# A first pair of the feed-forward block held back into a fifth seven-product block of w_down

## The chip, the cores and the metric

One NeuronCore of a Trainium2 chip runs the whole program. The metric is the device time of one execution in microseconds (us); for each kernel several executions are timed and the median is given. One more execution is profiled: it gives the trace from which all rows below are read, and a span, from its first to its last instruction. The engines are PE (TensorE, matmuls; its weight loads, PEld, run beside them), DVE (VectorE), ACT (ScalarE), POOL (GpSimd) and SP (SyncE, which here issues the loads of weights).

## The reference, cut to what matters

```python
def _swiglu(h, w_gu, w_down):
    g, u = jnp.split(h @ w_gu, 2, axis=-1)
    return (jax.nn.silu(g) * u) @ w_down

def _trunk(x, ...):
    for i in range(DEPTH):                      # DEPTH = 2
        h = _rmsnorm(x, norm_mix_g[i])
        x = x + (mlstm mixer if i == 0 else gla mixer)(h)
        h = _rmsnorm(x, norm_ffn_g[i])
        x = x + _swiglu(h, ffn_w_gu[i], ffn_w_down[i])
    return _rmsnorm(x, norm_final_g)
```

All is float32. Both request groups (512 and 256 tokens) are taken together, so x has T = 768 tokens by 1,024 features; the inner width DFF is 2,816. The change touches `_swiglu` alone.

## The kernel before

**Layout.** Activations lie with features on the 128 partitions: `xT` has 8 chunks of 128 features by 768 tokens, and tokens are taken in two halves of 384. A float32 product is made of three matmuls: each operand is cast to a high part (`w_hi`, `h_hi`, by ACT) and DVE or POOL subtract that from the operand for the low part (`w_lo`, `h_lo`); then hi*hi + hi*lo + lo*hi. Each matmul is 128 x 128 by 128 x 384.

**Weight tiles.** Weights arrive in tiles 256 columns wide in two slots s = 0, 1. A pair q is the two tiles (q, 0) and (q, 1). A tile gives 2 x 2 results (256 outputs = two blocks of 128, by two token halves); they go to four PSUM banks per slot, and these four results are called groups g = 0..3 (g // 2 is the token half).

**Plain tile** (`tile_seq`): each group takes k chunks x 3 matmuls. With 8 chunks that is 96 matmuls in a tile, with 4 chunks 48, with 2 chunks 24.

**Seven-product tile** (`fast_tile`, with `fast_work`, `fast_sums`, `fast_low`, `fast_high` on the other engines): Strassen's scheme in Winograd's form over the 2 x 2 blocks of the tile, 7 products in place of 8. For a gate or up tile that is 7 x 4 chunks x 3 = 84 matmuls (plain: 96), for a down tile with 4 chunks 7 x 2 x 3 = 42 (plain: 48). The price is work on the other engines: four sums over weight blocks for each tile (`fast_sums`, three of them at once, and one behind `fast_low` 1), sums over the activations (T1..T4, 1,536 elements a partition for the gate and up tiles, 768 for the down tiles), and the combination of the products: ACT copies partial results out of PSUM (`p1`, `u1`, `p5`, `u2`; semaphore `p_copied`), DVE adds.

**The feed-forward of a layer, in order.** The 2,816 inner columns are 11 groups of 256 (`GROUPS`), each with a gate tile and an up tile. Group 0 is plain (`first_pair`, pair `PGU`, 8 chunks). Groups 1 to 10 are seven-product tiles. A group gives 2 chunks of the inner activation. w_down runs over blocks of such chunks, four tiles m = 0..3 each (1,024 outputs):

- group 0 alone: a plain block of 2 chunks right behind `PGU` (two pairs at `PDN`, 4 x 24 = 96 matmuls);
- groups 1-2, 3-4, 5-6, 7-8: four seven-product blocks of 4 chunks (4 x 42 = 168 matmuls each), each between the gate and up tiles of two later groups (`fast_order`);
- groups 9-10: a plain block of 4 chunks at the end (two pairs at `PLAST`, 4 x 48 = 192 matmuls).

Every down tile is added to the residual `xT` by DVE.

**Around the first fast tile.** `first_pair` on DVE: products of gate and up for two groups g (`times`), four sums over the normed activations h (T1..T4, 1,536 elements each), the low parts of these and of the plain block. `first_operands` on ACT makes the high parts of the first fast tile. On every engine the instructions run in the written order. In `fast_work` ACT does, in this order: copy `p1`, `fast_high(t+1, 0)`, `(t+1, 1)`, copy `u1`, `fast_high(t+1, 2)`, copy `p5`, ... and `fast_high(t+1, 2)` waits for the three weight sums of tile t+1, which DVE makes at the start of `fast_work(t)`. PE's sixth product of tile t waits for the copy `p5`.

**Behind the last block.** Each group of the last 16 (n = 0..15) goes: DVE adds the bank to `xT`, ACT squares the result (`squares`), POOL adds the square to `sq_sum`. Between these stand the splits of the next tiles. In layer 0, DVE's order near the end is: residual of n = 12, low part of the next layer's first weight tile (first half; it needs ACT's cast, which stands behind ACT's square of n = 11), residual of n = 13, second half of the low part, residual of n = 14, norm (`last_pair`). PE, behind group n = 14, makes the column sum of the squares of half 0, which needs POOL's add of n = 13. ACT, behind its square of n = 14, loads the table for log and exp and makes 1/rms; DVE, ACT and POOL then make the first chunk of normed activations, and PE starts the next layer with it. In layer 1 (`final_pair`) DVE does the residuals of n = 8..11, then 12 scalings into `y_fin`, then the residuals of n = 12..15; PE's column sums (`token_sums`) need the square of n = 13, and the transposes of the output follow.

**POOL** clears `g_hi`, `g_lo` and `w_a2_raw` (which share memory with `ax0`..`ax3`) in layer 0 once the last up tile's first product is done.

Of the kernel before, what the change touches and what calls it, by code (L numbers as in the profile page):

```python
# [19 lines left out]
F32 = mybir.dt.float32  # L20
# [4 lines left out]
P = 128  # L25
# [18 lines left out]
BLOCKS = 6  # L44
PAIRS = 8 + GROUPS + 2 * BLOCKS
PQ, PK, PVAL, PO, POUT = 0, 1, 2, 4, 6
PGU, PDN, PFAST, PLAST = 8, 9, 11, PAIRS - 2
# [16 lines left out]
NA = BLOCKS - 2  # L64
B11, T1, B21, T2, T3, T4, B22 = range(7)
OPERAND = (B11, B21, T2, T1, T3, B22, T4)
PLAIN_LAST = {0: 1, 3: 2, 2: 3, 1: 4}
# [53 lines left out]
def build(nc, x_prompt, x_sample, norm_mix_g, norm_ffn_g, norm_final_g,  # L121
# [8 lines left out]
    with ExitStack() as ctx:  # L130
# [130 lines left out]
        def w_source(s, j, nk=4):  # L261

            return (w_block(s, 0, 0, nk), w_block(s, 0, 1, nk), s_tmp1[:, 0:nk, :], w_block(s, 1, 0, nk),
                    s_tmp0[:, 0:nk, :], w_block(s, 0, 0, nk), w_block(s, 1, 1, nk))[j]
# [17 lines left out]
        a_first = ((ax0, ax1), (ax2, ax3))  # L282

        def a_part(part, k, b):


            if b == 0:
                return a_first[part][k][:, :, :].rearrange("p c t -> p (c t)")
            return y_parts[:, 2 * (k // 2) + part, (2 + k % 2) * T:(3 + k % 2) * T]
# [7 lines left out]
        pair_of = (at, sg)  # L297
# [66 lines left out]
        def _(sp):  # L364
# [48 lines left out]
            for L in range(2):  # L413
# [66 lines left out]
        def _(pe):  # L480
# [22 lines left out]
            def a_of(b):  # L503
                return (lambda k: a_part(0, k, b)), (lambda k: a_part(1, k, b))
# [426 lines left out]
            for L in range(2):  # L931
# [124 lines left out]
                def a_first_before(half):  # L1056
                    def before(k):
                        pe.wait_ge(a_ready, 4 + 10 * L + 2 * half + k + 1)
                    return before

                def a_last_before(half):
                    def before(k):
                        pe.wait_ge(a_ready, 4 + 10 * L + (6 if k < 2 else 6 + PLAIN_LAST[k % 2 + 2 * half]))
                    return before

                q = q0 + PDN
# [7 lines left out]
                tile_begin(q, 0)  # L1074
                for half in range(2):
                    for last in side_by_side([of_tile(0, 2 * half + c) for c in range(2)], a_of(BLOCKS - 1), half, 4,
                                             a_last_before(half)):
                        last.then_inc(mm_done[0], 1)
                tile_seq(q, 1, a_of(BLOCKS - 1), 4)
                tile_seq(q + 1, 0, a_of(BLOCKS - 1), 4)  # L1080
                if L == 0:
                    tile_seq(q + 1, 1, a_of(BLOCKS - 1), 4, hook={2: lambda: first_sum(q0 + PLAST + 1, e + 2)})
                else:
                    tile_seq(q + 1, 1, a_of(BLOCKS - 1), 4)
# [29 lines left out]
        def _(act):  # L1114
# [31 lines left out]
            def fast_high(L, t, j):  # L1146
# [15 lines left out]
                nc.scalar.copy(unit(w_hi, j, nk), w_source(s, j, nk)).then_inc(op_hi if j < 6 else w_hi_ready, 1)  # L1162

            def a_high(src, k, b, cols, done, at_least):

                act.wait_ge(done, at_least)
                nc.scalar.copy(a_part(0, k, b)[:, cols], src).then_inc(a_hi_done, 1)
# [4 lines left out]
            def fast_work(L, t):  # L1172
# [9 lines left out]
                middle = kind == "up" and i % 2 == 0 and more  # L1182
                opens = kind == "gate" and i % 2 == 1 and i > 1
                n_sum = 4 * (NA * L + i // 2 - 1)
# [32 lines left out]
                if not more:  # L1217
                    split(q + 1, 0, nb=4)
# [4 lines left out]
                if after_gate:  # L1223
                    act.wait_ge(c_out, 3 * g_u + 3)
                    nc.scalar.activation(g_at[:, 2:4, :], g_at[:, 2:4, :], ACT.Silu).then_inc(s_act, 1)
                if opens:
# [19 lines left out]
                else:  # L1246
                    last_pair_parts(L, u, q, s)

            def last_rows_high():

                for r in range(2):
# [1384 lines left out]
```

## Time and profile before

| | us |
|---|---|
| median of 3 executions | 1744.02 (1743.03 to 1746.45) |
| the profiled execution's own time | 1744.98 |
| its span | 1743.2 |
| PE busy in it | 1707.3 (98%), 10,042 matmuls |
| DVE busy | 1165.4 (67%) |
| ACT busy | 834.0 (48%) |
| POOL busy | 229.5 (13%) |
| granted TensorE clock, mean | 0.998 of full speed |
| chain that ended last, by engine | PE 79%, DVE 14%, ACT 3% |

The busy time of an engine is a sum over the span; which engine sets the time of a stage is read from the rows where an engine's idle time ends, and from the starts of consecutive stages. Rows of the timeline have the start in us, the duration in us, the engine, the line, the operation, output and input, a count (x2: two instructions merged), and in square brackets the idle time before it with what ended it.

### The profile page before, as it was taken

To read this page: it belongs to the slowest core of one execution; us is meant where nothing else is said; L and a number is where in the kernel's file an instruction comes from. 1 tells how busy PE (TensorE), PEld (TensorE's weight loads), DVE (VectorE), ACT (ScalarE), POOL (GpSimd) and SP (SyncE) were. 2 spreads that over 40 slices of the span, in tenths; PEclk is the share of its full clock that TensorE was granted. 3 is DMA by queue.
4 is the path that set the end of the run, shared out by engine and by line. 5 is a ranking of instruction groups with operands and counts; after the bars stand their busy time and mean duration, and the time that the engine had idled before them with its cause. 6 is when DMAs were issued, how large, how long until landed. Compare 5 with 4: busy or idle time off the path is not lost.

```text
span 1743.2 us, 26390 instructions
## 1 busy us (share of the span) xinstructions
PE 1707.3 (98%) x10042; PEld 1665.6 (96%) x10042; DVE 1165.4 (67%) x2122; ACT 834.0 (48%) x1574; POOL 229.5 (13%) x253
## 2 busy tenths in 40 slices
PE   7999999999999999999999999999999999999998
PEld 6999888999999999999989999999999999999998
DVE  6142455448789898989561366632888888888875
ACT  5223455324455555555442346741445555555553
POOL 4000021360000000000230014425300000000003
PEclk9999999999999999999999999999999999999999
DMA  5320001411213131212232100041031121212112
GB/s 171 121 73 25 25 25 49 148 37 61 73 49 98 49 97 49 97 49 85 90 121 73 49 25 25 25 163 55 19 103 61 61 85 61 85 61 85 59 63 85
DMA packets 108940, 123.75 MB, mean 71 GB/s; under 512 B 4720, under 2 KB 105136, under 8 KB 108560
## 3 DMA queue, kind: packets, MB, share of 16 engines
q1 hardware_dynamic: 107760, 122.00, 21.3%
q8 instruction: 81, 1.33, 0.3%
q14 instruction: 43, 0.35, 0.1%
q10 hardware_dynamic: 1056, 0.07, 0.0%
HBM read 112.62 MB, written 9.44 MB: 70 GB/s over the span
## 4 chain that ended last, share of the span: by engine, by line
PE 79%; DVE 14%; ACT 3%; issue 2%; DMA 1%; POOL 0%; SPq 0%; DVEq 0%; ACTq 0%; POOLq 0%
PE bank L482 78%; DVE xT L1783 4%; DVE w_lo L1741 3%; DVE raw L1725 1%; DVE s_tmp L1728 1%; DVE qkv L1950 1%; DVE s_tmp L1722 1%; DVE xT L1968 1%; DVE w_lo L1699 1%; ACT w_hi L1120 1%; DMA raw<-in_mlstm_w_out_dram 0%; ACT u_five L1222 0%; DVE raw L1746 0%; DVE w_lo L1705 0%; DMA xs<-in_x_prompt_dram 0%
## 5 line engine op out<-in xcount | busy, mean ns | idle before, releaser
L482 PE MATMUL bank<-y_parts,w_hi 128*128 128x384 f32 x1920 | 494.8, 339 | 5.0 <-DVE w_lo L1699 3.3
L482 PE MATMUL bank<-h_hi,w_hi 128*128 128x384 f32 x1280 | 438.6, 343 | 4.5 <-DVE w_lo L1705 1.8
L482 PE MATMUL bank<-h_lo,w_hi 128*128 128x384 f32 x1280 | 432.2, 338 | 0.0
L482 PE MATMUL bank<-h_hi,w_lo 128*128 128x384 f32 x1280 | 431.9, 337 | 0.0
L482 PEld LDWEIGHTS bank<-y_parts,w_hi 128*128 128x128 f32 x1920 | 347.1, 188 | 8.6 <-DVE w_lo L1699 3.9
L482 PE MATMUL bank<-y_parts,w_lo 128*128 128x384 f32 x960 | 323.4, 337 | 0.0
L1162 ACT CAST w_hi<-raw 128x512 fp32r<-128x512 f32 (+1 forms) x360 | 188.9, 526 | 137.8 <-PE bank L482 137.6
L482 PEld LDWEIGHTS bank<-h_hi,w_hi 128*128 128x128 f32 x1280 | 240.6, 188 | 14.6 <-POOL h_lo L2499 3.5
L1741 DVE TENSOR_TENSOR w_lo<-raw,w_hi 128x512 fp32r<-128x512 f32 (+1 forms) x360 | 201.0, 568 | 62.9 <-ACT w_hi L1162 61.9
L482 PEld LDWEIGHTS bank<-h_lo,w_hi 128*128 128x128 f32 x1280 | 240.7, 188 | 1.2 <-issue 0.2
L482 PEld LDWEIGHTS bank<-h_hi,w_lo 128*128 128x128 f32 x1280 | 240.6, 188 | 0.6
L482 PEld LDWEIGHTS bank<-y_parts,w_lo 128*128 128x128 f32 x960 | 180.4, 188 | 0.0
L1699 DVE TENSOR_TENSOR w_lo<-raw,w_hi 128x2048 fp32r<-128x2048 f32 (+2 forms) x40 | 73.1, 1828 | 118.7 <-ACT w_hi L1120 118.5
L482 PE MATMUL bank<-ax,w_hi 128*128 128x384 f32 x512 | 131.4, 338 | 1.1
L482 PE MATMUL bank<-w_hi,h_lo 128*128 128x256 f32 x384 | 107.3, 279 | 0.0
L482 PE MATMUL bank<-w_hi,h_hi 128*128 128x256 f32 x384 | 107.2, 279 | 0.0
L482 PE MATMUL bank<-w_lo,h_hi 128*128 128x256 f32 x384 | 107.2, 279 | 0.0
L1968 DVE TENSOR_TENSOR xT<-xT,bank 128x384 f32<-128x384 f32 x96 | 53.0, 552 | 78.1 <-PE bank L482 73.6
L1120 ACT CAST w_hi<-raw 128x2048 fp32r<-128x2048 f32 (+2 forms) x43 | 64.8, 1506 | 72.9 <-PE bank L482 60.2
L482 PEld LDWEIGHTS bank<-ax,w_hi 128*128 128x128 f32 x512 | 92.1, 188 | 3.7 <-ACT u_five L1222 3.7
L2523 POOL TENSOR_TENSOR sq_sum<-sq_sum,sg 128x384 f32<-128x384 f32 x26 | 27.5, 1059 | 509.6 <-ACT sg L1326 501.0
L1741 DVE TENSOR_TENSOR w_lo<-s_tmp,w_hi 128x512 fp32r<-128x512 f32 (+1 forms) x144 | 81.7, 568 | 7.5 <-ACT w_hi L1162 7.3
(264 smaller groups left out, 2662.1 us busy)
## 6 DMA issues: line engine op xcount, KB each, us to landing
raw<-in_ffn_w_gu_dram SPq DMA_DIRECT2D x44, 1024.0 KB, 5.1
raw<-in_ffn_w_down_dram SPq DMA_DIRECT2D x40, 512.0 KB, 3.4
raw<-in_gla_w_in_dram SPq DMA_DIRECT2D x12, 1024.0 KB, 5.3
raw<-in_mlstm_w_in_dram SPq DMA_DIRECT2D x11, 1024.0 KB, 5.3
x_keep<-xT SPq DMA_DIRECT2D x2, 3072.0 KB, 10.7
xT<-x_keep SPq DMA_DIRECT2D x8, 768.0 KB, 6.6
raw<-in_mlstm_w_out_dram SPq DMA_DIRECT2D x4, 1024.0 KB, 7.0
raw<-in_gla_w_out_dram SPq DMA_DIRECT2D x4, 1024.0 KB, 6.2
```

What stands on the lines that cost most here:

```text
L482: return nc.tensor.matmul(out, lhsT, rhs, start=start, stop=stop, skip_group_check=chained)
L1120: nc.scalar.copy(w_hi[s][:, 0:nb, :], raw[s][:, 0:nb, :]).then_inc(w_hi_ready, 1)
L1162: nc.scalar.copy(unit(w_hi, j, nk), w_source(s, j, nk)).then_inc(op_hi if j < 6 else w_hi_ready, 1)
L1699: V.tensor_tensor(w_lo[s][:, 0:nb, :], raw[s][:, 0:nb, :], w_hi[s][:, 0:nb, :].bitcast(F32), ALU.subtract).then_inc(w_lo_ready, 1)
L1722: V.tensor_tensor(s_tmp0[:, 0:nk, :], w_block(s, 0, 0, nk), w_block(s, 1, 0, nk), ALU.subtract).then_inc(op_sum, 1)
L1725: V.tensor_tensor(w_block(s, 1, 0, nk), w_block(s, 1, 0, nk), w_block(s, 1, 1, nk), ALU.add).then_inc(op_sum, 1)
L1728: V.tensor_tensor(s_tmp1[:, 0:nk, :], w_block(s, 1, 0, nk), w_block(s, 0, 0, nk), ALU.subtract).then_inc(op_sum, 1)
L1741: V.tensor_tensor(unit(w_lo, j, nk), w_source(s, j, nk), unit(w_hi, j, nk).bitcast(F32), ALU.subtract).then_inc(op_lo if j < 6 else w_lo_r ...
L1783: return V.tensor_tensor(out, out, src, ALU.add)
L1950: V.scalar_tensor_tensor(out=h_chunk(c, half), in0=xT[:, c, halves[half]], scalar=gain[e][:, c:c + 1], in1=rstd[:, half, :], op0=ALU.mult, ...
L1968: V.tensor_tensor(x, x, src, ALU.add).then_inc(taken[s], 1)
L2523: G.tensor_tensor(sq_sum[:, g // 2, :], sq_sum[:, g // 2, :], sg[:, n % 4, :], ALU.add).then_inc(sq_acc, 1)
```

## The change

`BLOCKS` goes from 6 to 5 with another meaning: five seven-product blocks (groups 0-1, 2-3, 4-5, 6-7, 8-9) and one plain block at the end with the 2 chunks of group 10 alone. The plain block behind `PGU` is gone; the products of group 0 stay in `sg` until group 1 is there. The order of tiles is now

```
gate 0, up 0 (plain) | gate 1, up 1 | gate 2, up 2, down 0-1 (m 0..3), gate 3, up 3 | ... | gate 10, up 10, down 8-9 | down 10 (plain)
```

What moves with it:

- `first_pair` on DVE: the four `times` go behind the activation sums and the first weight parts of the first fast tile; the weight sums of that tile (`fast_sums(L, 0)`) come right behind the third activation sum, and its `s_tmp` lies in `at`, since slot 1 is still in use.
- `first_operands` on ACT: casts of T2, T1, T3, T4 between the casts of the first fast tile.
- `middle` (B11 and T1 of a down block) falls on the up tiles of odd groups, `opens` (the other five operands) on the gate tiles of even groups; the rhythm relative to the down block is as before.
- the low and high parts of group 10's activations (`last_high`, `last_low`, 128 x 768 each, two of each) are made during the first two tiles of the last fast down block; the log/exp table is loaded in the last up tile.
- the splits of the last four tiles are of 2 chunks (512 elements) instead of 4 (1,024).
- POOL's clearing waits for the sixth product of the last fast down tile.

```diff
-BLOCKS = 6
-PAIRS = 8 + GROUPS + 2 * BLOCKS
+BLOCKS = 5
+PAIRS = 31
-    out = [("gate", 1, 0), ("up", 1, 0), ("gate", 2, 0), ("up", 2, 0)]
-    for b in range(1, BLOCKS - 1):
-        out += [("gate", 2 * b + 1, 0), ("up", 2 * b + 1, 0)] + [("down", b, m) for m in range(4)]
-        out += [("gate", 2 * b + 2, 0), ("up", 2 * b + 2, 0)]
+    out = [("gate", 1, 0), ("up", 1, 0)]
+    for b in range(1, BLOCKS + 1):
+        out += [("gate", 2 * b, 0), ("up", 2 * b, 0)] + [("down", b, m) for m in range(4)]
+        if b < BLOCKS:
+            out += [("gate", 2 * b + 1, 0), ("up", 2 * b + 1, 0)]
...
 # PE
-                tile_seq(q, 0, a_of(0), 2, (a_first_before(0), None, a_first_before(1), None))
-                tile_seq(q, 1, a_of(0), 2)
-                tile_seq(q + 1, 0, a_of(0), 2)
-                tile_seq(q + 1, 1, a_of(0), 2)
                 for t in range(NF):
                     fast_tile(L, t)
...
-                tile_seq(q, 1, a_of(BLOCKS - 1), 4)
-                tile_seq(q + 1, 0, a_of(BLOCKS - 1), 4)
+                pe.wait_ge(a_ready, 4 + 2 * (L + 1))
+                for i in range(2):
+                    for s in range(2):
+                        hook = {2: lambda: first_sum(q0 + PLAST + 1, e + 2)} if L == 0 and i == s == 1 else None
+                        tile_seq(q + i, s, a_of, 2, hook=hook)
...
 # ACT
+                if last and m < 2:
+                    last_high(L, m)
                 if not more:
-                    last_rows_high()
+                    split(q + 1, 0, nb=2)
...
+            def first_operands(L):
+
                 t_high(L, 2)
+                fast_high(L, 0, 0)
+                fast_high(L, 0, 1)
                 t_high(L, 1)
+                fast_high(L, 0, 2)
+                fast_high(L, 0, 3)
                 t_high(L, 3)
+                fast_high(L, 0, 4)
                 t_high(L, 4)
                 fast_high(L, 0, 5)
                 fast_high(L, 0, 6)
...
 # DVE, first_pair
+                fast_sums(L, 0)
+                t_low(L, 2, 1)
+                fast_low(L, 0, 0)
+                fast_low(L, 0, 1)
                 dve.wait_ge(t_sum, 4 * L + 3)
                 V.tensor_tensor(b21, b21, b22, ALU.subtract).then_inc(t_sum, 1)
...
+                t_low(L, 3, 3)
+                for g in range(4):
+                    times(g)
+                fast_low(L, 0, 4)
+                t_low(L, 4, 4)
+                fast_low(L, 0, 5)
+                fast_low(L, 0, 6)
...
+            def last_low(L, r):
+
+                dve.wait_ge(a_hi_done, 2 * L + r + 1)
+                hi, lo = [a_part(part, r).rearrange("p (c t) -> p c t", c=2) for part in range(2)]
+                V.tensor_tensor(lo, sg[:, r:4:2, :], hi.bitcast(F32), ALU.subtract).then_inc(a_ready, 1)
...
 # POOL
-                    pool.wait_ge(p_done, 6 * (NF - 1) + 1)
+                    pool.wait_ge(p_done, 6 * NF)
```

## Rows read from the trace of the kernel before

**Rows 1.** The page: span and share of busy time of PE.

```profile
span 1743.2 us, 26390 instructions
PE 1707.3 (98%) x10042; PEld 1665.6 (96%) x10042; DVE 1165.4 (67%) x2122; ACT 834.0 (48%) x1574; POOL 229.5 (13%) x253
```

**Rows 2.** Busy time by window, a down tile: window, length, busy us of each engine.

```profile
526.50:534.00 7.50, 7.50 (x45) 7.50 (x44) 7.29 (x19) 4.56 (x12) 0.00 (x0) 1.00 0.22 72
```

**Rows 3.** Timeline of PE: plain block's start, fast tile's stall, two down tiles' starts.

```profile
415.40 0.51 PE L482 MATMUL bank<-ax,w_hi 128*128 128x384 f32 x2
...
443.61 0.44 PE L482 MATMUL bank<-h_hi,w_hi 128*128 128x384 f32 x1 [0.61 <-ACT u_five L1222]
...
521.08 0.51 PE L482 MATMUL bank<-ax,w_hi 128*128 128x384 f32 x2
...
528.39 0.51 PE L482 MATMUL bank<-ax,w_hi 128*128 128x384 f32 x2
```

**Rows 4.** Timeline of ACT from the end of the first pair.

```profile
406.82 1.01 ACT L1273 ACTIVATE sg<-bank 128x384 f32<-128x384 f32 x2 [3.72 <-PE bank L482]
...
408.24 2.86 ACT L1266 CAST y_parts<-qkv 128x1536 fp32r<-128x1536 f32 x2
```

**Rows 5.** Timeline of DVE from the first pair to the stall.

```profile
399.00 1.22 DVE L1936 TENSOR_TENSOR h_lo<-qkv,h_hi 128x384 fp32r<-128x384 f32 x2
...
402.47 1.75 DVE L1912 TENSOR_TENSOR qkv<-qkv 128x1536 f32<-128x1536 f32 x1
...
417.87 2.52 DVE L1968 TENSOR_TENSOR xT<-xT,bank 128x384 f32<-128x384 f32 x4
...
439.13 1.29 DVE L1741 TENSOR_TENSOR w_lo<-raw,w_hi 128x512 fp32r<-128x512 f32 x2
...
441.78 0.69 DVE L1728 TENSOR_TENSOR s_tmp<-raw 128x512 f32<-128x512 f32 x1
```

**Rows 6.** Timeline of DVE: an operand's low part, and weight sums inside a down block.

```profile
501.14 0.95 DVE L1759 TENSOR_TENSOR y_parts<-sg,y_parts 128x768 fp32r<-128x768 f32 x1
...
538.64 0.43 DVE L1728 TENSOR_TENSOR s_tmp<-raw 128x256 f32<-128x256 f32 x1
```

**Rows 7.** Timeline of PE: last block of layer 0, start of layer 1.

```profile
844.63 0.51 PE L482 MATMUL bank<-y_parts,w_hi 128*128 128x384 f32 x2
...
883.05 0.41 PE L482 MATMUL bank<-h_hi,g_hi 128*128 128x384 f32 x1 [2.42 <-POOL h_lo L2499]
```

**Rows 8.** Timeline of DVE there.

```profile
865.41 0.95 DVE L2460 TENSOR_TENSOR g_lo<-gate_raw,g_hi 128x768 fp32r<-128x768 f32 x1
...
875.16 1.48 DVE L2383 TENSOR_TENSOR w_lo<-raw,w_hi 128x1024 fp32r<-128x1024 f32 x1
876.78 0.56 DVE L1968 TENSOR_TENSOR xT<-xT,bank 128x384 f32<-128x384 f32 x1
```

**Rows 9.** Timeline of ACT there.

```profile
871.52 1.90 ACT L1120 CAST w_hi<-raw 128x2048 fp32r<-128x2048 f32 x1
...
877.37 0.52 ACT L1326 ACTIVATE sg<-xT 128x384 f32<-128x384 f32 x1 [1.57 <-DVE xT L1968]
...
879.21 0.58 ACT L1303 ACTIVATE rstd<-bank,eps_col 128x384 f32<-128x384 f32 x1
```

**Rows 10.** Timeline of POOL there.

```profile
868.69 1.01 POOL L2523 TENSOR_TENSOR sq_sum<-sq_sum,sg 128x384 f32<-128x384 f32 x1 [0.17 <-POOL sq_sum L2523]
...
875.93 1.56 POOL L2523 TENSOR_TENSOR sq_sum<-sq_sum,sg 128x384 f32<-128x384 f32 x1 [0.38 <-ACT sg L1326]
```

**Rows 11.** Timelines at the end of layer 1: PE, DVE, DVE, PE.

```profile
1694.17 0.51 PE L482 MATMUL bank<-y_parts,w_hi 128*128 128x384 f32 x2
...
1720.62 4.86 DVE L2400 TENSOR_SCALAR y_fin<-xT,vec 128x384 f32<-128x384 f32 x12
...
1725.40 0.54 DVE L1968 TENSOR_TENSOR xT<-xT,bank 128x384 f32<-128x384 f32 x1
...
1728.97 0.80 PE L482 MATMUL bank<-ones,sq_sum 128*128 128x1 f32 x6 [0.60 <-POOL sq_sum L2523]
```

More of the change, by code:

```diff
@@ L1181, in fast_work @@
                 x, y = sg, at
-                middle = kind == "up" and i % 2 == 0 and more
-                opens = kind == "gate" and i % 2 == 1 and i > 1
-                n_sum = 4 * (NA * L + i // 2 - 1)
+                middle = kind == "up" and i % 2 == 1
+                opens = kind == "gate" and i % 2 == 0
+                last = kind == "down" and i == BLOCKS
+                n_sum = 4 * (NA * L + (i + 1) // 2 - 1)
                 if t >= 2:
@@ L1246, in fast_work, with last_high @@
                 else:
-                    last_pair_parts(L, u, q, s)
-            def last_rows_high():
-                for r in range(2):
-                    nc.scalar.copy(a_part(0, r, BLOCKS - 1).rearrange("p (c t) -> p c t", c=2),
-                                   sg[:, r:4:2, :]).then_inc(a_hi_done, 1)
-            def last_pair_parts(L, u, q, s):
-                a_high(at[:, 0, :], 2, BLOCKS - 1, halves[0], c_out, 3 * u + 1)
-                a_high(at[:, 3, :], 3, BLOCKS - 1, halves[1], c_out, 3 * u + 2)
-                a_high(at[:, 2, :], 2, BLOCKS - 1, halves[1], c_out, 3 * u + 3)
-                a_high(at[:, 1, :], 3, BLOCKS - 1, halves[0], taken[s], 4 * q + 4)
-                split(q + 1, 1, nb=4)
+                    split(q + 1, 1, wait=False, nb=2)
+            def last_high(L, r):
+                t_u = FT.index(("up", GROUPS - 1, 0))
+                act.wait_ge(taken[t_u % 2], 4 * (PAIRS * L + PFAST + t_u // 2) + 4)
+                nc.scalar.copy(a_part(0, r).rearrange("p (c t) -> p c t", c=2), sg[:, r:4:2, :]).then_inc(a_hi_done, 1)
             def t_high(L, n):
@@ L1647, in _ @@
                 first_pair(L, q0 + PGU)
-                for s in range(2):
-                    split(q0 + PDN + 1, s, nb=2)
                 first_operands(L)
@@ L1773, in fast_work @@
                 own = pair_of[i % 2]
-                middle = kind == "up" and i % 2 == 0 and more
-                opens = kind == "gate" and i % 2 == 1 and i > 1
-                n_unit = 7 * (NA * L + i // 2 - 1)
-                n_sum = 4 * (NA * L + i // 2 - 1)
+                middle = kind == "up" and i % 2 == 1
+                opens = kind == "gate" and i % 2 == 0
+                last = kind == "down" and i == BLOCKS
+                n_unit = 7 * (NA * L + (i + 1) // 2 - 1)
+                n_sum = 4 * (NA * L + (i + 1) // 2 - 1)
                 def x_at(r, half):
@@ L1810, in fast_work @@
                     V.tensor_tensor(x[:, 0:2, :], x[:, 2:4, :], x[:, 0:2, :], ALU.subtract).then_inc(au_sum, 1)
-                if not more:
-                    last_rows_low(L)
+                if last and m < 2:
+                    last_low(L, m)
                 dve.wait_ge(p_copied, 4 * u + 1)
@@ L1852, in fast_work @@
                     add(x_at(1, 1), u2).then_inc(c_out, 1)
-                if not more:
-                    last_low(L, 1)
                 if middle:
```

143 lines of the change are left out of this document (34 added, 109 removed).

## The prediction, made blind

> **What bounds the kernel now.** I read the page first: PE is busy for 1707.3 of 1743.2 us [rows 1]. That alone says that fewer matmuls can help and that anything which stops PE is paid in full. What it does not say is how much room the other engines have in the few places that the change touches, so I then read three stretches engine by engine in the timeline: the entry into the first seven-product tile, one down block, and the end of each layer.
>
> Inside a down block PE never stops: the tile that begins at 521.08 is followed by the next at 528.39, 42 matmuls in 7.31 us, 0.174 us each [rows 3]. The reader is to see in the window beside it that DVE is busy for 7.29 of 7.50 us there [rows 2]: PE sets the time, but DVE has nothing left to give. At the entry, PE does stop, for 0.61 us, on the copy of a partial result by ACT [rows 3]; that copy stands in ACT's order behind a cast that needs DVE's three weight sums for the next tile, which end at 441.78 + 0.69 = 442.47, and PE goes on 1.14 us after that [rows 3, 5]. At the end of layer 0 PE waits 2.42 us for POOL's first low part [rows 7], and at the very end 0.60 us for POOL's last sum of half 0 [rows 11].
>
> **The gain.** Each layer loses the plain block of 2 chunks (96 matmuls) and half of the plain block of 4 chunks (192 become 96), and gets one more seven-product block (168). In matmuls that is 24 fewer a layer, 24 x 0.174 = 4.2 us, 8.4 us in both. I don't take this figure as the result, because the three blocks stand in different places; I cost each place by itself, in us a layer.
>
> **Entry, the plain block taken away.** It ran from 415.40 [rows 3]: 96 x 0.174 = -16.7. But it was also the cover under which DVE and ACT made the operands of the first fast tile. Without it the first fast tile could begin at 415.40. Is it fed? The high part of T2 is the first operand that must wait: ACT is held by the gate results of half 1 at 406.82, two activations, then the cast; two such casts took 2.86, one some 1.4, so it ends near 409.2 [rows 4]. DVE has done its norm work at 399.00 + 1.22 = 400.2 [rows 5], and three activation sums of 1.75 and three weight sums of some 0.7 [rows 5] end near 407.8, so it stands ready. From 409.2 DVE has, in its written order, five operations of 1,536 elements (four low parts and the last sum; 1.68 from start to start, 1.75 each [rows 5]) 8.4, seven weight low parts at half of 1.29, less the overlap, 0.60 [rows 5] 4.2, the fourth weight sum 0.7, four products of gate and up at 0.5 to 0.6 (by the residual adds, 2.52 for four, the top of it [rows 5]) 2.0, and the next tile's three weight sums 2.1. Together 17.4, so they end at 426.6, and PE's sixth product can begin at 426.6 + 1.14 = 427.7. PE itself would be there 60 matmuls after 415.40, at 425.8. Stall 1.9. The kernel before has the same stall in a smaller size: its fast tile could begin at 415.40 + 16.7 = 432.1, its sixth product at 442.5, and it began at 443.61, 1.1 late [rows 3]. So +0.8. The earlier products have their operands in time by the same count (the third needs its weight part near 417.3 and is due at 419.6). If DVE loses nothing at the start the term is 0.3; if each of its waits costs a little more, up to 2. The instructions of this part are only moved or dropped; the loads of weights for the first fast tile start when the splits of the first pair are done, which comes before, so they don't bind. The rule that I use is the row: sums end, plus 1.14.
>
> **The fifth fast block.** 168 x 0.174 = +29.2. Its operand work (seven high, seven low parts, four sums of 768 elements) falls on the up and gate tiles before it, in the same rhythm as for the other four, which run without a stall, so I cost it at nothing; if that cover failed it would be one low part of 0.95 [rows 6] or so. New is that DVE must also make two low parts of 768 elements for group 10 (0.95 each [rows 6], 0.87 from start to start) in the first two tiles of this block, where it has no room [rows 2], and ACT loads the table (1.3 us) in the up tile before, which delays DVE's part by some 0.4. The first tile of a block has about 0.4 of idle DVE time. Slack: the third tile begins at 528.39 + 7.31 = 535.70, its sixth product is due at 540.9, and the sums end at 538.64 + 0.43 = 539.07 [rows 3, 6], so with 1.14 there is 0.7 to spare. 1.8 + 0.4 - 0.4 - 0.7 = 1.1. Bounds 0 and 1.8. The fourth tile has no successor among the fast tiles, so DVE catches up in it.
>
> **End of layer 0.** Before, from the start of the last block to the first matmul of the next layer: 883.05 - 844.63 = 38.4 [rows 7], of which 33.4 matmuls. Call S the start of the last block after the change. It has 96 matmuls, 16.7, and a group of results every 1.04 instead of 2.09. Behind each group stand a residual add on DVE, a square on ACT and an add on POOL, and these did not shrink. The residual of n = 14 was at 876.78 [rows 8], 0.8 behind 844.63 + 180 x 0.174, of which I keep 0.55 as the lag of the hand-over (the rest was a wait for the last operands of this block). So group 7 is ready for DVE at S + 8.9. Then, in the written orders: square of n = 7 until 10.0; ACT's split (0.6) until 10.6; ACT's cast of the gate weights 0.8; DVE's low part of them 0.95 [rows 8] until 12.3; DVE's residuals of n = 8 to 11 at 0.65 (2.52 for four [rows 5]), the last starting at 14.2; ACT's square of n = 11 until 15.3; ACT's cast of the next layer's first tile 1.90 [rows 9] until 17.2. The residual of n = 14 came 876.78 - 873.42 = 3.36 behind the end of that cast [rows 8, 9], which is DVE's two halves of the low part with a residual between. So it comes at S + 20.5, though PE has the group at 16.2: 4.3 late. From that residual to the next layer's first matmul it is 883.05 - 876.78 = 6.27 (square, table load and logarithm at 879.21, norm, cast, POOL's low part) [rows 7, 8, 9]. Restart at S + 26.8. Change against 38.4: -11.6, not -16.7.
>
> POOL runs beside it: 13 adds, 1.01 + 0.17 = 1.18 apart when it doesn't wait [rows 10], more than a group's 1.04, so it too falls behind; I get n = 13 done near S + 21.5, in time for the logarithm at S + 22.9. An add that began inside DVE's split took 1.56 instead of 1.01 [rows 8, 10]. The Trainium skill, page "SBUF — State Buffer", section "Who interferes with whom", says that a DVE instruction with both inputs in SBUF and a GpSimd instruction that reads SBUF exclude each other, the later one waits in full. The trace agrees (875.93 begins 0.77 into a split of 1.48). By it two adds would each be up to 1 us later; that would eat the 1.4 that they have, and the restart would be up to 0.5 later, which I leave to the range.
>
> **End of layer 1.** Before: 1743.2 - 1694.17 = 49.0 [rows 1, 11]. Here is no gate cast: residual of n = 8 at S + 11.3, of n = 11 at 13.2, 12 scalings from 13.8, which take 1725.40 - 1720.62 = 4.78, so n = 12 at 18.6; PE's column sums 1728.97 - 1725.40 = 3.57 behind it, at 22.2; the end 14.2 behind those [rows 11]. 36.4, so -12.6. Before, the last matmuls of the block covered most of these scalings.
>
> **Sum.** Layer 0: -16.7 + 0.8 + 29.2 + 1.1 - 11.6 = +2.8. Layer 1: -16.7 + 0.8 + 29.2 + 1.1 - 12.6 = +1.8. Together +4.6: 8.4 of matmuls saved, 13 given back. Against the profiled span of 1743.2 that is 1747.8; the profiled execution took 1744.98 in all, 0.96 above the median of the runs, so I add the difference to the median: 1744.0 + 4.6 = 1748.6.
>
> **Rivals.**
> A, faster: the ends keep up. If the residual of n = 14 starts when PE has the group, S + 16.2, layer 0 restarts at 22.5 (-15.9), and if layer 1's sums follow the last matmul as before, -16.7: -1.5 and -2.3, together -3.8, so 1740.2. For it: DVE has gaps between groups in that stretch now. Against: the order on ACT and DVE is written, and the chain through group 7 has no gap in it. It decides at 17.7 for that residual, where layer 0 breaks even. Chance 0.12.
> B, no change: the entry and the block cost nothing (DVE's slack is larger than I count), only the ends lose: 4.6 - 2 x 1.9 = +0.8, 1744.8. For it: DVE's busy time counts some overlap between neighbours. Chance 0.30.
> C, much slower: the entry costs 2 and the block 1.8 a layer, as at their upper bounds, and POOL's blocking 0.5: +4.6 + 2.4 + 1.4 + 0.5 = +8.9, in its milder half about +7, 1751. For it: the third product's copy is only 0.45 ahead by my count of ACT. Chance 0.10.
> Forecast: 0.48, its own range 1746 to 1751.
>
> What this kernel's measurement can tell from no change is about 0.2%, 3.5 us: faster means below 1740.5, slower above 1747.5. Of the forecast some 0.4 lies above that line and 0.08 below; with C slower is 0.50; B and the rest same, 0.39; most of A faster, 0.11. Range: from A's 1740.5 to 1752.
>
> **What would show it.** In the new trace: 9,994 matmuls; PE idle before the first fast tile's sixth product near 1.9 instead of 1.1, ended by the same copy; a stop of PE in the third tile of the fifth down block; from the start of the last block to the next layer's first matmul 26.8 (entry wait of the column sum near 4 to 5 us), and 36.4 to the end. The prediction is wrong if DVE's residuals of n = 8 to 14 follow the groups at 1.04, or if the first fast tile waits at an earlier product than the sixth.

## The result and the profile after

The changed kernel is slower: 1757.47 us median of 4 executions (1755.93 to 1758.78), the kernel before beside it on the same chip 1743.53 (1743.01 to 1746.45). The ratio is 1.0072 with an interval of 1.0061 to 1.0084. I had predicted 1748.6 and a range up to 1752, so the direction was the likelier one that I gave, but the time lies 5.5 us outside the range. The span is 1757.0 us against 1743.2, 13.8 more; predicted was 4.6 more.

Read first, the page of the kernel after. To be compared with [rows 1]:

```profile
span 1757.0 us, 26582 instructions
PE 1707.6 (97%) x9994; PEld 1666.4 (95%) x9994; DVE 1212.2 (69%) x2232; ACT 863.1 (49%) x1652; POOL 231.5 (13%) x253
```

The 9,994 matmuls are the 48 fewer that were counted (24 a layer), and yet PE is as long busy as before (1707.3): the matmuls that are left must have become slower somewhere. That is the first sign that a term was missing from my sum, and it is on the second line that one reads.

The stops of PE in the timeline after, with the starts of the last plain block (`h_lo` takes the place of `y_parts`), to be laid beside [rows 3, 7, 11]:

```profile
427.57 0.44 PE L482 MATMUL bank<-h_hi,w_hi 128*128 128x384 f32 x1 [1.50 <-ACT u_five L1197]
849.20 0.62 PE L482 MATMUL bank<-ax,w_hi 128*128 128x384 f32 x2 [0.27 <-ACT u_five L1197]
858.71 0.51 PE L482 MATMUL bank<-h_lo,w_hi 128*128 128x384 f32 x2
881.62 1.62 PE L482 MATMUL bank<-sq_sum,ones 128*128 128x384 f32 x2 [7.13 <-POOL sq_sum L2452]
887.13 0.41 PE L482 MATMUL bank<-h_hi,g_hi 128*128 128x384 f32 x1 [2.07 <-POOL h_lo L2428]
1282.66 0.44 PE L482 MATMUL bank<-h_hi,w_hi 128*128 128x384 f32 x1 [1.50 <-ACT u_five L1197]
1713.52 0.51 PE L482 MATMUL bank<-h_lo,w_hi 128*128 128x384 f32 x2
1738.13 1.41 PE L482 MATMUL bank<-ones,sq_sum 128*128 128x1 f32 x6 [7.79 <-POOL sq_sum L2452]
1739.41 2.80 PE L1087 MATMUL bank<-ident,y_fin 128*128 128x128 f32 x12
1744.42 6.04 PE L1087 MATMUL bank<-ident,y_fin 128*128 128x128 f32 x36
```

From these and the rows of before, layer 0 (for layer 1 the same subtractions; before's sixth product there began at 1293.04, after the restart of 883.05):

| stretch | predicted | layer 0 | layer 1 |
|---|---|---|---|
| entry: sixth product of the first fast tile | -15.9 | 427.57 - 443.61 = -16.0 | -16.1 |
| from there to the start S of the last block | +30.3 | 431.1 - 401.0 = +30.1 | +29.7 |
| S to the next layer's first matmul | -11.6 | 28.4 - 38.4 = -10.0 | |
| after that restart | 0 | +1.6 | |
| S to the end | -12.6 | | 43.5 - 49.0 = -5.5 |
| sum | +2.8, +1.8 | +5.7 | +8.1 |

So two terms held within 0.6 us and the ends did not. The +1.6 stands in the distance from the restart to layer 1's entry: 395.5 us here, where the run with filling matmuls, below, needs 393.9 for the same instructions; layer 1's entry is -16.1 against that distance. The windows of the kernel after say why (length; busy time of PE, PEld, DVE, ACT and POOL; then the granted clock as a share of full speed, the DMA share and GB/s):

```profile
870.00:880.00 10.00, 4.49 (x26) 4.17 (x25) 7.73 (x10) 5.07 (x8) 8.58 (x8) 0.90 0.40 126
880.00:885.00 5.00, 3.38 (x8) 2.46 (x8) 1.64 (x4) 2.91 (x4) 2.48 (x2) 0.52 0.64 197
885.00:890.00 5.00, 2.93 (x13) 2.90 (x13) 5.00 (x8) 3.04 (x6) 4.31 (x4) 0.82 0.05 15
890.00:900.00 10.00, 10.00 (x55) 10.00 (x54) 6.76 (x4) 3.36 (x4) 5.72 (x5) 0.92 0.08 16
1730.00:1738.00 8.00, 0.34 (x2) 0.02 (x1) 7.89 (x16) 1.51 (x3) 3.65 (x4) 0.79 0.00 0
1738.00:1742.00 4.00, 3.87 (x18) 3.90 (x19) 2.08 (x5) 2.71 (x5) 1.00 (x1) 0.50 0.00 0
1742.00:1746.00 4.00, 4.00 (x21) 4.00 (x21) 0.66 (x2) 0.95 (x2) 0.00 (x0) 0.50 0.52 197
```

PE had stood for 7.13 and 7.79 us, and when it went on its clock was at the lower of its two levels, 1.2 in place of 2.4 GHz (0.50). At the very end it stayed there: from the last column sums to the end it takes 18.87 us instead of 14.23 (1743.2 - 1728.97 [rows 11]): 4.6. The 36 last transposes alone take 6.04, those of before, which ran at full clock, 4.13. In layer 0 the clock came back near 885, about where PE's second wait (2.07 us) begins, and fell once more behind that wait, while PE worked:

```profile
887.90 0.34 PE L482 MATMUL bank<-h_lo,w_hi 128*128 128x384 f32 x1
888.28 0.53 PE L482 MATMUL bank<-h_hi,w_hi 128*128 128x384 f32 x1
888.60 0.53 PE L482 MATMUL bank<-h_lo,w_hi 128*128 128x384 f32 x1
891.73 0.34 PE L482 MATMUL bank<-h_hi,w_lo 128*128 128x384 f32 x1
```

Between 888.28 and 891.48 some 11 matmuls are 0.32 us apart instead of 0.174: 11 x 0.146 = 1.6. Together 6.2 us of clock. The Trainium skill, page "TensorE: Matmul & The Clock Gate", Part 1, knows the two levels and that an idle PE falls to the lower; the trace agrees (0.50 behind both waits), and my sum had no such term.

The rest is in DVE and POOL of the kernel after, behind S = 858.71, to be laid beside [rows 8, 10]:

```profile
870.27 1.66 DVE L2389 TENSOR_TENSOR g_lo<-gate_raw,g_hi 128x768 fp32r<-128x768 f32 x1
876.74 1.95 DVE L2330 TENSOR_TENSOR w_lo<-raw,w_hi 128x1024 fp32r<-128x1024 f32 x1 [1.91 <-ACT w_hi L1099]
880.55 0.54 DVE L1918 TENSOR_TENSOR xT<-xT,bank 128x384 f32<-128x384 f32 x1
1727.51 7.17 DVE L2350 TENSOR_SCALAR y_fin<-xT,vec 128x384 f32<-128x384 f32 x12
```

```profile
877.78 1.76 POOL L2452 TENSOR_TENSOR sq_sum<-sq_sum,sg 128x384 f32<-128x384 f32 x1 [0.17 <-POOL sq_sum L2452]
879.84 1.64 POOL L2452 TENSOR_TENSOR sq_sum<-sq_sum,sg 128x384 f32<-128x384 f32 x1 [0.30 <-ACT sg L1290]
1730.84 0.99 POOL L2452 TENSOR_TENSOR sq_sum<-sq_sum,sg 128x384 f32<-128x384 f32 x1 [0.17 <-POOL sq_sum L2452]
```

The gate's low part took 1.66 instead of 0.95, the low part of the next tile's first half 1.95 (1.23 in the kernel before, 1.22 in the run with small adds below), two adds 1.76 and 1.64 instead of 1.01. The residual of n = 14 comes at S + 21.8 (predicted 20.5) and the restart at S + 28.4 (26.8): 1.3 late by DVE, and 0.3 more between the two. That 0.3 is on ACT, which had its table at 881.66 + 1.28 = 882.94 and then waited for the column sum:

```profile
883.28 0.58 ACT L1267 ACTIVATE rstd<-bank,eps_col 128x384 f32<-128x384 f32 x1 [0.34 <-PE bank L482]
```

The sum's two matmuls took 1.62 at the low clock, 0.88 in the kernel before. POOL's add of n = 13, for which PE stood, ended at 881.48; at full clock the sum would have been ready near 882.5 (an estimate, 881.62 + 0.88), before the table. So PE's wait ends with POOL, but what set the restart is DVE's residual of n = 14, then the table, then the low clock. In layer 1 the 12 scalings took 7.17 instead of 4.86 [rows 11], and the column sums come at S + 24.6 (22.2).

### The profile page after: what moved, and what is told of

The parts are those of the page before. It is cut to its first block, busy times and chain, and to the rows that moved or that the text cites. A ratio compares the mean times of both kernels' runs of the same rounds, so it can differ in the third digit from the quotient of the medians.

```text
span 1757.0 us, 26582 instructions
## 1 busy us (share of the span) xinstructions
PE 1707.6 (97%) x9994; PEld 1666.4 (95%) x9994; DVE 1212.2 (69%) x2232; ACT 863.1 (49%) x1652; POOL 231.5 (13%) x253
## 4 chain that ended last, share of the span: by engine, by line
PE 77%; DVE 15%; issue 3%; ACT 3%; DMA 1%; POOL 0%; SPq 0%; DVEq 0%; ACTq 0%; POOLq 0%
PE bank L482 76%; DVE xT L1739 4%; DVE w_lo L1702 3%; DVE qkv L1900 1%; DVE raw L1686 1%; DVE s_tmp L1689 1%; DVE s_tmp L1683 1%; ACT w_hi L1099 1%; DVE w_lo L1660 1%; DVE xT L1918 1%; DMA raw<-in_mlstm_w_out_dram 0%; PE bank L1087 0%; ACT u_five L1197 0%; DVE raw L1707 0%; DVE h_lo L1886 0%
## 5 line engine op out<-in xcount | busy, mean ns | idle before, releaser
L482 PE MATMUL bank<-h_lo,w_hi 128*128 128x384 f32 x1408 | 466.5, 339 | 0.0
L482 PE MATMUL bank<-y_parts,w_hi 128*128 128x384 f32 x1792 | 461.9, 339 | 4.5 <-DVE w_lo L1660 3.3
L482 PEld LDWEIGHTS bank<-y_parts,w_hi 128*128 128x128 f32 x1792 | 324.7, 188 | 6.9 <-DVE w_lo L1660 3.9
L482 PE MATMUL bank<-y_parts,w_lo 128*128 128x384 f32 x896 | 302.0, 337 | 0.0
L1141 ACT CAST w_hi<-raw 128x512 fp32r<-128x512 f32 (+1 forms) x400 | 205.2, 514 | 137.5 <-PE bank L482 137.5
L482 PEld LDWEIGHTS bank<-h_lo,w_hi 128*128 128x128 f32 x1408 | 264.9, 189 | 1.9 <-issue 0.8
L1702 DVE TENSOR_TENSOR w_lo<-raw,w_hi 128x512 fp32r<-128x512 f32 (+1 forms) x400 | 217.6, 553 | 60.1 <-ACT w_hi L1141 59.3
L1660 DVE TENSOR_TENSOR w_lo<-raw,w_hi 128x2048 fp32r<-128x2048 f32 (+1 forms) x32 | 64.1, 2002 | 114.3 <-ACT w_hi L1099 114.3
L1141 ACT CAST w_hi<-s_tmp 128x512 fp32r<-128x512 f32 (+1 forms) x156 | 80.2, 514 | 16.7 <-DVE s_tmp L1689 16.2
L1099 ACT CAST w_hi<-raw 128x2048 fp32r<-128x2048 f32 (+1 forms) x35 | 56.4, 1611 | 64.2 <-PE bank L482 53.2
```

The source lines that it names most:

```text
L482: return nc.tensor.matmul(out, lhsT, rhs, start=start, stop=stop, skip_group_check=chained)
L1099: nc.scalar.copy(w_hi[s][:, 0:nb, :], raw[s][:, 0:nb, :]).then_inc(w_hi_ready, 1)
L1141: nc.scalar.copy(unit(w_hi, j, nk), w_source(s, j, nk, t)).then_inc(op_hi if j < 6 else w_hi_ready, 1)
L1660: V.tensor_tensor(w_lo[s][:, 0:nb, :], raw[s][:, 0:nb, :], w_hi[s][:, 0:nb, :].bitcast(F32), ALU.subtract).then_inc(w_lo_ready, 1)
L1702: V.tensor_tensor(unit(w_lo, j, nk), w_source(s, j, nk, t), unit(w_hi, j, nk).bitcast(F32), ALU.subtract).then_inc(op_lo if j < 6 else w_l ...
```

## Experiments

Theory: the whole miss is in the two ends, and has two parts: the clock falls at PE's long waits (6.2 us), and DVE and POOL lengthen each other since the shorter block leaves POOL a backlog of adds (1.6 us at the restart, of which the rows above give 0.3 to the clock; 2.4 at the last sums). Rival: something in the fifth block or in the entry costs more than the stops show. A second rival: the written order on DVE alone makes the waits. The times of before differ by up to 2 us between chips, so I compare ratios to the kernel before; 0.1% is 1.7 us. The profiled executions also differ by 2 us in the time at which they reach layer 0's entry, before anything that was changed: 427.57 above, 425.3 to 425.7 in four of the runs below. The granted clock between 296 and 308 us was 0.86 in the first and in the kernel before, 1.00 in those four. So distances within one trace are read, not starts.

**Filling matmuls.** 36 and 38 matmuls that nobody reads, into a bank that is written again or no longer used, so that PE does not stand.

```diff
+def fill(n, b):
+    for _ in range(n):
+        mm(bank[b][:, 0:HT], w_hi[1][:, 0, 0:P], h_lo[:, 4, 0:HT], True, True)
...
-hook = {2: lambda: first_sum(q0 + PLAST + 1, e + 2)}
+hook = {2: lambda: (fill(36, 7), first_sum(q0 + PLAST + 1, e + 2))}
...
+fill(38, 2)
 token_sums(0)
```

> The changed kernel with matmuls whose result nobody reads put where PE waits at both ends of layers: 36 (6.3 us of work) in front of the column sum of half 0 in layer 0, where PE waited 7.1 us, and 38 (6.6 us) in front of the last column sums, where it waited 7.8. Theory 1 (part of the loss is TensorE's granted clock: it fell to 0.5 behind both waits because PE had stood still): the waits stay as long, but the clock stays at 1.0; the output transposes take some 4 us instead of 6 (36 of them), layer 1's start loses its 1.6 us, the end its 4.6 us; 1757.5 - 6.2 = 1751. Theory 2 (the clock has nothing to do with PE's waits, or the waits alone make the time): within 1 us of 1757.5, and the low clock is still in the windows behind both waits.

Measured 1751.46, ratio 1.0042 (1.0025 to 1.0058) against 1.0072: 74 more matmuls make it 5.2 us faster. Its windows and its last transposes:

```profile
870.00:880.00 10.00, 9.02 (x52) 8.73 (x51) 7.00 (x9) 5.56 (x9) 8.50 (x8) 1.00 0.31 101
1738.00:1742.00 4.00, 3.91 (x36) 3.67 (x34) 3.13 (x6) 2.72 (x5) 0.00 (x0) 1.00 0.94 356
```

```profile
1734.31 0.83 PE L482 MATMUL bank<-ones,sq_sum 128*128 128x1 f32 x6 [1.18 <-POOL sq_sum L2457]
1737.79 4.13 PE L1092 MATMUL bank<-ident,y_fin 128*128 128x128 f32 x36
```

The clock is 1.00, the transposes take 4.13 as before. From the restart to layer 1's entry it is 393.9 instead of 395.5, from the last sums to the end 13.6 instead of 18.9. The scalings still took 7.21, so these are not lengthened by the clock. That the clock has a part is shown; its size is 5.2 us by the two ratios, whose intervals leave some 3.5 us on either side, and 6.9 by the trace.

**Small adds.** POOL adds only 8 of 384 columns of each square; the sums of squares are thereby incomplete.

```diff
-G.tensor_tensor(sq_sum[:, g // 2, :], sq_sum[:, g // 2, :], sg[:, n % 4, :], ALU.add
+G.tensor_tensor(sq_sum[:, g // 2, 0:8], sq_sum[:, g // 2, 0:8], sg[:, n % 4, 0:8], ALU.add
```

> The changed kernel with POOL's adds of squares behind the last block done on 8 columns instead of 384 (the sums behind the last norm of each layer are left unfinished). Theory 1 (in these stretches POOL is late and its adds and DVE's operations hold each other up): the 12 scalings at the end of layer 1 take 4.8 us instead of 7.2, the low parts in layer 0 go back from 1.25 and 1.95 to 0.7 and 1.2, and PE's wait in layer 0 ends some 2 us or more earlier, in layer 1 some 2.4; with the clock still low 1753, if the shorter waits also keep the clock, near 1749. Theory 2 (the written order of DVE and ACT alone makes the waits; POOL is beside it): below 1 us less than 1757.5, durations unchanged.

Measured 1748.42, ratio 1.0025 (1.0013 to 1.0036), 8.2 us below the kernel after: the lower of the two times expected, but not under its condition, as the clock fell here too (column sum 1.62 below, 12 transposes 2.77, the last 36 at 4.13 again). DVE and POOL of it, and PE's waits:

```profile
867.82 0.96 DVE L2389 TENSOR_TENSOR g_lo<-gate_raw,g_hi 128x768 fp32r<-128x768 f32 x1
873.60 1.22 DVE L2330 TENSOR_TENSOR w_lo<-raw,w_hi 128x1024 fp32r<-128x1024 f32 x1 [1.92 <-ACT w_hi L1099]
1722.36 4.04 DVE L2350 TENSOR_SCALAR y_fin<-xT,vec 128x384 f32<-128x384 f32 x12
```

```profile
871.91 0.20 POOL L2452 TENSOR_TENSOR sq_sum<-sq_sum,sg 128x8 f32<-128x8 f32 x1 [0.46 <-ACT sg L1290]
874.12 0.76 POOL L2452 TENSOR_TENSOR sq_sum<-sq_sum,sg 128x8 f32<-128x8 f32 x1 [2.01 <-ACT sg L1290]
```

```profile
876.62 1.62 PE L482 MATMUL bank<-sq_sum,ones 128*128 128x384 f32 x2 [4.03 <-POOL sq_sum L2452]
1728.81 0.80 PE L482 MATMUL bank<-ones,sq_sum 128*128 128x1 f32 x6 [3.07 <-POOL sq_sum L2452]
```

Every lengthened operation is back at its short duration, and PE waits 3.1 and 4.7 us less. From the last sums to the end it is 16.1 instead of 18.9, so some 3 us of the gain are clock. The run takes away POOL's own time as well as the blocking; the two were not tried apart, and how much of the waits is blocking is read from durations only. The 8-column add says how the blocking works: alone it takes 0.20, but the one that begins at 874.12, inside DVE's low part of 873.60 to 874.82, ends at 874.88, when that is over.

**Scalings last.** In `final_pair` the 12 scalings go behind the residuals of n = 12 to 15.

```diff
+for g in range(4):
+    add_residual(q, 1, g, 6 + g % 2)
 for half in range(2):
     for c in range(6):
         scaled(c, half)
-for g in range(4):
-    add_residual(q, 1, g, 6 + g % 2)
-    dve.wait_ge(taken[1], 4 * q + g + 1)
-    scaled(6 + g % 2, g // 2)
```

> The changed kernel with DVE's 12 scalings of the final norm moved behind the last four residual adds. Theory 1 (the scalings stand before the residual of n = 12, so they are the wait at the end): PE's column sums start 2 to 4 us earlier, but then the transposes wait for the scalings, so the time falls by 1 to 4 us: 1753.5 to 1756.5; the low clock stays, as PE still stands still for several us. Theory 2 (POOL's queue of adds sets the column sums): they start less than 1 us earlier and the time stays within 1 us of 1757.5.

Measured 1755.18, ratio 1.0062 (1.0047 to 1.0077). The wait is halved and the other half comes back one step later:

```profile
1731.96 0.80 PE L482 MATMUL bank<-ones,sq_sum 128*128 128x1 f32 x6 [3.98 <-POOL sq_sum L2452]
1735.89 2.82 PE L1087 MATMUL bank<-ident,y_fin 128*128 128x128 f32 x12 [3.12 <-DVE y_fin L2350]
```

The sums come 3.8 us earlier behind the third tile of the fifth block (30.3 instead of 34.1), and the rest takes 2.5 more (21.4 instead of 18.9). Order alone gives 1 to 2 us; the intervals of the two ratios overlap, so its size is not clear of noise. The clock is low behind the two short waits too (12 transposes in 2.82, against 1.51 at full clock).

**Order of layer 0's end.** ACT's squares of n = 12 to 14 before the cast of the next layer's first tile, DVE's residuals of n = 13, 14 before the low halves.

```diff
-if L == 0:
-    split(PAIRS, 0)
 squares(q, 2 * L + 2, range(12, 15))
+if L == 0:
+    split(PAIRS, 0)
```

> Only the end of layer 0 is changed: ACT makes the squares of n = 12 to 14 before it casts the high half of the next layer's first tile, and DVE the residuals of n = 13 and 14 before the low halves. Theory (the written order and POOL's backlog of adds both make the restart late, and PE's long wait then lowers its clock): DVE reaches the last residual near 877, but POOL's adds still end near 881, so the column sum moves little, 0.5 to 2 us earlier, PE's wait 5 to 6.5 us instead of 7.1, and the time is 1755.5 to 1757.5. Rival (DVE's order alone sets the restart): the column sum 3.5 us earlier, PE's wait near 3.5, and with some of the 1.6 us of clock back the time is 1753 or less. Second rival: the high half made later delays the first matmul of the next layer by itself, and the time is 1757.5 or more although the column sum is earlier.

Measured 1756.28, ratio 1.0069 (1.0054 to 1.0084), within what the theory said and not to be told from the 1.0072 of the kernel after (PE's wait, 6.58, is a little above the 5 to 6.5 expected); the column sum is 31.9 us behind the third tile of the fifth block, instead of 32.4, and still waits for POOL:

```profile
878.78 1.62 PE L482 MATMUL bank<-sq_sum,ones 128*128 128x384 f32 x2 [6.58 <-POOL sq_sum L2456]
```

With this the second rival falls, at this end: with DVE's order repaired ACT waits 2.61 us for the column sum, where it waited 0.34, and POOL's adds bind. In the changed kernel the two chains, DVE's order and POOL's adds, end within 0.5 us of each other, so mending one alone brings no more.

**The last block twice.** Each group of the last block computes its product a second time, so that PE has the 96 matmuls a layer that the change took away there.

```diff
+if kdim == 2:
+    side_by_side([of_tile(s, g)], parts, g // 2, kdim, before)
```

> The changed kernel with each group of the last plain block done twice over, 96 matmuls (16.7 us) more in each layer, the same result. Theory 1 (at both ends the chain behind the residual adds sets the time, not PE): the ends take what they took in the kernel before, layer 0 38.4 us to the restart instead of 28.7 plus 1.6 of low clock, layer 1 49.0 instead of 43.8; together +13, 1770, for +33.4 of matmuls, and no low clock. Theory 2 (the ends are PE's time, the loss is elsewhere): +33.4, 1791.

Measured 1770.62, ratio 1.0151 (1.0136 to 1.0167), 26.3 us above before. The ends took 37.7 and 47.7 us (38.4 and 49.0 in the kernel before), 2.0 less together, and the granted clock from 860 to 950 was 1.00. Entry and fifth block then cost 26.3 + 2.0 = 28.3, and my terms for them are 2 x 14.4 = 28.8. The first rival falls.

**The short last block alone.** The kernel before, whose last block computes 2 of its 4 chunks only and so leaves out the other two: the one part of the change in which the miss must lie.

```diff
-tile_seq(q, 1, a_of(BLOCKS - 1), 4)
+tile_seq(q, 1, a_of(BLOCKS - 1), 2)
...
-split(q + 1, 0, nb=4)
+split(q + 1, 0, nb=2)
```

> The kernel before, with one part of the change alone: its last plain block computes only two of the four chunks of its product, so this leaves out work (the other two chunks are not added to the result) and has 96 matmuls less in each layer, 33.4 us in both. If PE's matmuls were all that counts, 1710. By my record's end terms (11.6 and 12.6 us saved) 1719.5. By the theory that the short block also lets PE stand for some 7 us twice, that DVE and POOL lengthen each other there and that the clock falls afterwards: the ends save 9.7 - 1.6 and 5.2 us, together 13.3, and the time is 1730 to 1731, with granted clocks of 0.5 to 0.8 in the windows behind both waits.

Measured 1729.69, ratio 0.9918 (0.9903 to 0.9932): 96 matmuls a layer, 33.4 us, taken out of the end bring 14.3 us. The waits and clock of the changed kernel are all there:

```profile
869.00 1.62 PE L482 MATMUL bank<-sq_sum,ones 128*128 128x384 f32 x2 [7.89 <-POOL sq_sum L2523]
1713.55 1.41 PE L482 MATMUL bank<-ones,sq_sum 128*128 128x1 f32 x6 [8.56 <-POOL sq_sum L2523]
```

```profile
860.00:870.00 10.00, 2.11 (x10) 1.52 (x8) 6.34 (x8) 6.13 (x9) 8.45 (x8) 0.71 0.31 96
1710.00:1715.00 5.00, 1.45 (x7) 1.48 (x8) 4.68 (x9) 2.85 (x4) 2.99 (x3) 0.50 0.00 0
```

The two halves of the change add up: +26.3 and -14.3 is +12.0, measured were 12.6 (ratio 1.0072).

**The copy `p5` first.** ACT copies `p5` before `fast_high(t+1, 2)`, in the first fast tile and the last of each down block.

```diff
-if more:
+p5_first = t == 0 or (kind == 'down' and m == 3)
+if more and not p5_first:
     fast_high(L, t + 1, 2)
...
 nc.scalar.copy(u_slot(u, "p5"), bank[4 * s + 2][:, 0:HT]).then_inc(p_copied, 1)
+if more and p5_first:
+    fast_high(L, t + 1, 2)
```

> ACT copies the fifth product's result before the cast for the next tile, in the first fast tile of a layer and in the last of each down block. Theory (PE's stop of 1.5 us in the first fast tile is only the position of this copy): the stop goes, layer 0 and layer 1 each gain 1.3 to 1.9 us, and the time is 3 us below the kernel after, near 1754.5. Rival (DVE's weight sums set the entry, and PE stops a little later at the next operand instead): the time stays at 1756.5 to 1758, with a wait of the same size in the second fast tile.

Measured 1751.49, ratio 1.0042 (1.0028 to 1.0056), 5.2 us less where 3 were expected. The stop of 1.50 is gone, and with it smaller ones behind the down blocks, one of which in the kernel after is

```profile
768.16 0.62 PE L482 MATMUL bank<-ax,w_hi 128*128 128x384 f32 x2 [0.45 <-ACT u_five L1197]
```

Against the run on layer 0's end, which has the old order here, PE is busy for 100.00 instead of 98.50 us between 400 and 500, and for 359.64 instead of 358.85 between 500 and 860: 2.3 in layer 0. Between 1270 and 1700, layer 1, it is 429.74 instead of 427.75: 2.0. Together 4.3.

**All repairs, with too little filling** (22 and 20 matmuls), and **with enough** (34, 20 and 17 more before the transposes):

```diff
-fill(22, 7)
+fill(34, 7)
...
 token_sums(0)
+fill(17, 2)
```

> The kernel after with all the repairs at once: the order of layer 0's end, the fifth product's copy first, the scalings behind the last residuals, and filling matmuls whose results nobody reads in PE's two waits (22 and 20 of them, less than the waits were), so that the clock stays. Theory (the loss is clock, order and the mutual lengthening, in this sizes: clock 6.3, entry copy 3, scalings 2.3, order 1): 1743 to 1746, which is what the kernel before needs. Rival (each repair only moves the wait to POOL's adds, which none of them shortens): 1748 to 1750, the value of the filling alone less the entry copy.

> The run before with all repairs, but with enough filling matmuls: 34 before layer 0's column sum, 20 before the last sums and 17 more between these sums and the transposes, so that PE stands under 1.5 us at each place. Theory (the waits of 2.8 and 3.2 us that were left in that run had let the clock fall again): granted clock 1.00 in every window at both ends, and the time 4 to 6 us less, ratio to the kernel before 0.999 to 1.002. Rival (the short filling was not what missed; the lengthening of DVE and POOL sets the end): ratio 1.003 to 1.004 as in that run.

The first: 1750.86, ratio 1.0042 (1.0027 to 1.0056), which missed its 1743 to 1746: waits of 2.84 and 3.19 us were left, and the granted clock behind them was 0.50 (880 to 885) and 0.60 and 0.51 (1730 to 1742). The second: 1746.18, ratio 1.0006 (0.9997 to 1.0014), with a clock of 1.00 in all of these windows:

```profile
880.80 0.88 PE L482 MATMUL bank<-sq_sum,ones 128*128 128x384 f32 x2 [1.57 <-POOL sq_sum L2465]
1729.08 0.83 PE L482 MATMUL bank<-ones,sq_sum 128*128 128x1 f32 x6 [0.47 <-POOL sq_sum L2465]
```

```profile
880.00:885.00 5.00, 1.94 (x8) 1.38 (x8) 3.84 (x5) 2.52 (x5) 3.31 (x3) 1.00 0.38 111
1730.00:1738.00 8.00, 7.88 (x60) 7.33 (x60) 6.47 (x18) 2.91 (x7) 0.19 (x1) 1.00 0.25 92
```

29 more matmuls, 5 us of them, save 6 by the two ratios. Layer 0's second wait was still 2.83 there, more than the expectation allowed, and the clock did not fall. The changed kernel with every repair is level with the kernel before.

**The copy first, in the kernel before.** The same diff as above.

> The kernel before, with ACT's copy of the fifth product's result ahead of the cast for the next tile, in the first fast tile and in the last of each down block. The repair of the entry doesn't need the change, so it should help here too: PE's stops of 0.61 at the entry and of some 0.55 at the ends of the four blocks go, 1.1 to 1.7 us a layer, ratio to the kernel before 0.998 to 0.9988. Rival (in this kernel the five activations sums and casts behind the copy set the entry, and the stop only moves): ratio 0.9995 to 1.0005.

Measured 1742.51 against 1744.12, ratio 0.9986 (0.9978 to 0.9995), on the chip of the run above. In layer 0 PE is busy for 1.2 us more up to 860 than in the kernel before (99.98 and 359.73 against 99.36 and 359.15), as expected. That is the fastest version here, by a little. The change, repaired as far as I could, stays 0.2% behind it.

## Why the prediction was wrong, by its own steps

- **Entry** (-15.9): right, -16.0 and -16.1, by the very wait that was named. The three weight sums ended at 426.4 (I had 426.6) and PE went on 1.14 behind them, as by the rule of the row. By my count the sixth product was 427.57 - 425.8 = 1.8 late where I had 1.9; the idle time that the row shows, 1.50, is a little less, as in the kernel before (0.61 beside my 1.1).
- **Fifth block** (+30.3): right within 0.6, in part by luck. The stop in its third tile is 0.27 where I had 1.1; small stops behind the down blocks (0.15 and 0.45 are two of them), which I had not counted, fill part of the gap.
- **End of layer 0** (-11.6): the path was right (residual of n = 14, table, restart), the size was not: -10.0. The step that failed is that I took DVE's durations from rows in which it was hardly held up. "DVE's low part of them 0.95 until 12.3" took 1.66 and ended at S + 13.2; "3.36 behind the end of that cast" was 3.85, with a first half of 1.95. So the residual of n = 14 came at S + 21.8 instead of 20.5. I had cited the exclusion of DVE and POOL, but priced it on POOL's side alone, "two adds", "up to 0.5", left to the range; here DVE was the later one as well. "I get n = 13 done near S + 21.5" was S + 22.8, four adds being 0.5 to 0.75 longer; it was in time all the same until the low clock doubled the column sum, which cost 0.34. "Entry wait of the column sum near 4 to 5 us" was 7.13.
- **End of layer 1** (-12.6): -5.5. The step "12 scalings ..., which take 1725.40 - 1720.62 = 4.78" took a duration from a stretch in which POOL made one add; after the change it makes four there (1727.29 to 1731.83), and the scalings took 7.1 (+2.3). The step "the end 14.2 behind those" failed by 4.6, the clock.
- **The missing term.** No step priced what the clock does when PE stands for 7 us. I had predicted the long waits themselves and put them in the sum as waits only. It cost 1.6 behind the restart, 0.3 before it and 4.6 at the end, 6.5 of the 9.2 us by which the sum was short; the lengthening is another 3.7 (1.3 and 2.4); the entry and block terms, 28.8 in my sum and 27.7 by the trace, go the other way. The 1.6 is not a fixed price: behind waits of 6.58 and 1.96 us the run on layer 0's order needed only 393.9 us from the restart to layer 1's entry.
- **Rivals.** A (faster) and B (no change) needed ends or blocks that keep up; the fifth block nearly did, the ends did not. C had the sign of the miss but put it in the wrong places: the entry and the block, at 2.0 and 1.8 a layer, where 0.7 and 0.9 were measured at most.

## What to carry to other kernels

When matmuls are taken from a stretch in which the engines behind PE are already busy, count how long PE will then stand, and price the work after the wait at the lower clock as well as the wait, here 2 us in one place and 4.6 in the other. Before taking a duration from a row, see what ran beside it: DVE's and POOL's operations here are short or long by up to 0.75 us according to the other engine, and a shorter PE stage moves them on top of each other. If such a wait cannot be removed, matmuls that nobody reads can be worth their place: 74 of them made this kernel 5 us faster.

## What the runs showed of the hardware that was not expected

- An add of 8 columns on POOL took 0.20 us alone and 0.76 when it began within a DVE subtraction with both inputs in SBUF; it ended 0.06 behind that. DVE's own operations wait as well: 0.95 became 1.66, 1.22 became 1.95. That fits the exclusion which the prediction cites from the Trainium skill, page "SBUF — State Buffer", section "Who interferes with whom"; I had allowed 0.5 us for it at the restart, and it was 1.3.
- Scalings, with one input in SBUF besides a column of gains, took 4.04 us for twelve with tiny adds beside them, 4.86 in the kernel before with one full add, and 7.17 with four: some 0.8 for each add of 1.0. I had taken them for independent of POOL.
- The length of a wait did not say by itself whether the clock fell. Behind 3.98 and 3.12 us, behind 2.84 and 1.96, and behind a single 3.07 (12 transposes in 2.77) it was at the lower level; behind 1.57 and 2.83, and behind 0.98 and 3.24, it was not. Waits of 0.89 and 2.42 in the kernel before left it at 1.00, and nearly the same ones, 0.89 and 2.44 in the run "the copy first, in the kernel before", were followed by matmuls 0.32 us apart from 881.60 to 884.16. How long PE then stays at the lower level differed between profiles of nearly the same program: after waits of 7.79 us the copy-first variant had 1.00 again some 5 us behind the last sums (its 36 transposes took 4.13), the kernel after some 10 us behind them (0.50 until 1748, its transposes 6.04). What sets this is left open.
